# A decoder trunk on eight cores: the first layer's down weights get a bf16 copy between their third and fourth fetch

**Trace summary.** How to read it: one execution, slowest core, us unless ns; L and a number is a source line. 1 busy time by engine, 2 the same in 40 slices (tenths; PEclk the granted TensorE clock), 3 DMA queues, 4 the chain that set the end, 5 groups by cost and what they waited for, 6 DMA issues and landing times.

```text
span 1652.0 us, 35140 instructions; the slowest of 8 cores (1639.1 to 1652.0 us)
## 1 busy us (share of the span) xinstructions
PE 1585.9 (96%) x11831; PEld 978.1 (59%) x11831; DVE 998.0 (60%) x2125; ACT 619.8 (38%) x1160; POOL 452.5 (27%) x773
## 2 busy tenths in 40 slices
PE   5899999999999999999998999999899999999998
PEld 3454446766657665566564757656564477676443
DVE  6765655765558776565545564588676477664333
ACT  3834324544236543242323342244442365422100
POOL 6342122221223223331323322243343322222110
PEclk9999999999999999999999999999899999999999
DMA  9798899969959989978799868589898756355541
GB/s 202 160 161 134 158 149 193 162 103 176 171 113 205 156 178 166 198 181 197 205 199 210 153 124 160 129 183 184 170 206 192 164 143 142 110 172 177 180 157 74
DMA packets 76526, 272.36 MB, mean 165 GB/s; under 512 B 8656, under 2 KB 10352, under 8 KB 76320
## 3 DMA queue, kind: packets, MB, share of 16 engines
q0 software_dynamic: 56800, 204.50, 65.7%
q1 hardware_dynamic: 13120, 47.74, 8.7%
q10 hardware_dynamic: 6432, 17.88, 2.9%
HBM read 374.36 MB, written 44.60 MB: 254 GB/s over the span
## 4 chain that ended last, share of the span: by engine, by line
PE 87%; DMA 6%; ACT 2%; issue 2%; DVE 2%; POOL 1%; ACTq 0%; DVEq 0%; POOLq 0%; SPq 0%
PE bank L1065 36%; PE bank L1085 18%; PE bank L790 11%; PE bank L1125 7%; PE bank L1156 3%; PE bank L1207 3%; DMA wt<-wall 2%; PE bank L781 1%; PE bank L939 1%; DMA X<-tb 1%; DMA X<-sin 1%; PE bank L1004 1%; DMA sts<-X 1%; DMA nks<-p 1%; PE bank L1019 0%
## 5 line engine op out<-in xcount | busy, mean ns | idle before, releaser
L1065 PE MATMUL bank<-hT,wt 128*128 128x264 bf16 (+3 forms) x4224 | 672.5, 315 | 4.9 <-DVE hT L784 2.3
L1065 PEld LDWEIGHTS bank<-hT,wt 128*128 128x128 bf16 x4224 | 408.4, 98 | 222.7 <-issue 10.1
L1085 PE MATMUL bank<-wt,af 128*128 128x512 bf16 x1452 | 326.0, 380 | 7.5 <-DMA wt<-wall 3.5
L649 POOL DMA_DIRECT2D wt<-wall x284 | 161.3, 570 | 614.9 <-PE bank L1065 194.2
L1069 ACT ACTIVATE ft<-bank 128x320 f32<-128x320 f32 (+3 forms) x264 | 122.4, 465 | 410.2 <-PE bank L1065 388.0
L1070 DVE SCALAR_TENSOR_TENSOR ft<-ft,bank 128x320 f32<-128x320 f32 (+3 forms) x264 | 137.2, 521 | 196.3 <-ACT ft L1069 195.6
L1085 PEld LDWEIGHTS bank<-wt,af 128*128 128x128 bf16 x1452 | 139.8, 98 | 171.5 <-issue 12.8
L1091 DVE SCALAR_TENSOR_TENSOR X<-bank,X 128x512 f32<-128x512 f32 (+1 forms) x140 | 93.1, 666 | 151.1 <-PE bank L1085 148.8
L1071 DVE TENSOR_TENSOR af<-ft,bank 128x320 bf16<-128x320 f32 (+3 forms) x264 | 137.5, 521 | 51.0 <-PE bank L1065 34.5
L662 POOL TENSOR_TENSOR st<-st,mhalf 128x1 f32<-128x1 f32 (+5 forms) x153 | 130.4, 853 | 19.5 <-DVE mask L692 0.2
L775 ACT ACTIVATE hb<-X 128x1024 bf16<-128x1024 f32 x68 | 71.8, 1057 | 153.9 <-DVE X L1091 60.1
(11 more groups left out here) (213 smaller groups left out, 1676.0 us busy)
## 6 DMA issues: line engine op xcount, KB each, us to landing
wt<-wall POOLq DMA_DIRECT2D x260, 512.0 KB, 9.5
wt<-wsc POOLq DMA_DIRECT2D x104, 512.0 KB, 6.1
wsc<-wt SPq DMA_DIRECT2D x44, 512.0 KB, 9.4
X<-xin SPq DMA_DIRECT2D x18, 512.0 KB, 10.2
wt<-wall POOLq DMA_DIRECT2D x24, 384.0 KB, 7.5
y<-X ACTq DMA_DIRECT2D x16, 512.0 KB, 8.3
X<-sin SPq DMA_DIRECT2D x16, 512.0 KB, 9.2
sts<-X ACTq DMA_DIRECT2D x16, 512.0 KB, 7.7
```

The costliest lines, as they stand in the source:

```text
L649: S.op("pool", lambda e: e.dma_start(out=b.ap[:, 0:cols], in_=wall[g][:, 0:cols]), w=[b], dma=b, nbytes=512 * cols, lead=lead, prio=prio)
L1065: i = e.matmul(b.ap[:, 0:n], lhsT=w.ap[:, o + k * 128:o + k * 128 + 128], rhs=hT[st.par][:, k, lo:lo + n], start=(k == 0), stop=(k == 7))
L1085: i = e.matmul(b.ap[0:n], lhsT=act[k].ap[:, st.sl(blk)], rhs=w[k // 4].ap[:, (k % 4) * 512:(k % 4) * 512 + 512], start=(k == 0), stop=(k = ...
```

**Old kernel.**

| | before |
|---|---|
| median of 3 runs | 1653.05 us |
| profiled execution, its own time | 1653.56 us |
| span of its slowest core (all cores 1639.1 to 1652.0) | 1652.0 us |
| PE busy | 1585.9 us (96%) |
| PE's share of the chain that ended last | 87% (DMA 6%) |
| PE's longest wait on a DMA: L1306 for X<-sin, between 800 and 1300 us | 4.1 us, once |
| PE's waits on a weight load: L1085 for wt<-wall | 3.5 us, once |
| fetches of wt from wall / from wsc, stores to wsc | 284 / 112 / 48 |
| DMA from HBM read, written | 374.36 MB, 44.60 MB |

**Computes.**

```
D_MODEL = 1024
D_FF = 2816
...
def _ffn(x, g, w_gate, w_up, w_down):
    h = _rms(x, g)
    return x + (jax.nn.silu(h @ w_gate) * (h @ w_up)) @ w_down
...
for l in range(DEPTH):          # DEPTH = 2
    ...                         # mixer of layer l
    xp = _ffn(xp, norm_ffn[l], w_gate[l], w_up[l], w_down[l])
    xs = _ffn(xs, norm_ffn[l], w_gate[l], w_up[l], w_down[l])
```

**Change tried.** The first layer's twelve down tiles join `KEEP`. At their third fetch (stage C) the buffer is also stored to `wsc`, and at the fourth (stage D) they are read from there.

```
+THIRD = ["d0_%d%d%d" % (kg, h, k) for kg in range(2) for h in range(2) for k in range(3)]
-KEEP = FIRST + (["o0%d%d" % (h, k) for h in range(2) for k in range(2)] + ["gu0_%d" % j for j in range(2, 22, 5)]
+KEEP = FIRST + THIRD + (["o0%d%d" % (h, k) for h in range(2) for k in range(2)] + ["gu0_%d" % j for j in range(2, 22, 5)]
         + ["gu1_%d" % j for j in range(0, 22, 2)] + ["gu1_21"] + ["d1_%d%d%d" % (kg, h, k) for kg in range(2) for h in range(2) for k in range(3)])
...
-            if seen[name] == (1 if name in FIRST else 2) and name in KEEP:
+            if seen[name] == (1 if name in FIRST else 3 if name in THIRD else 2) and name in KEEP:
                 kept[name] = k = Buf("kept " + name)
                 S.op("sp", lambda e: e.dma_start(out=wsc[g][:, 0:cols], in_=b.ap[:, 0:cols]), r=[b], w=[k], dma=Second(b), nbytes=256 * cols, lead=lead - 0.1)
```

**After the run.** Run time went down by 0.54%.

The changed kernel takes 1643.84 us, against 1653.05 us before. This is the median of five runs, four of them between 1641.55 and 1643.88 us; the fifth, in which a die ran at a clearly lower clock, took 1931.5 us, and such runs are left out of every comparison here. The ratio to the kernel before on the same chip is 0.9946, with a 95% interval of 0.9933 to 0.9958: 0.5% faster, about 9 us.

What follows compares the result with a forecast made beforehand. The prediction took TensorE to bound the kernel almost everywhere. Its terms, -3.4 for the wait, -1.5 for lighter traffic and +0.5, summed to about -4.4 us, giving 1648.7 us, range 1642 to 1657 us.

Steps and rivals of the forecast that it cites:

- the stores would be free: Third pass, 950 to 1100 us: the twelve stores fit into free DMA time and cost nothing to one microsecond.
- the one visible wait on a weight load: Fourth pass, loads issued 1056 to 1320 us: a down projection waits 3.5 us; the change should remove 3.4 us.
- The second gain: Fourth pass, 1150 to 1200 us: lighter DMA traffic may give back 1 to 2 us of TensorE idle, clock included.
- The risk: Behind the third pass: reordering by a few microseconds either way; strongest adverse case 1658 us; slower by over 0.2%: 0.21.

**Why the prediction was right on the way and the place, and half as large.**

**The main cause.** Before, the second half of the last down projection of the fourth pass waited for its weights near 1300 us, 3.1 to 5.2 us on seven of the eight cores, and TensorE's granted clock fell in or right behind that wait. Between two common points around it the cores took 153.0 us in the mean, and 147.2 us after. Waiting made 3.8 us of that in the mean, and the matmuls that ran at a lowered clock behind the wait 1.9 us more: 5.7 of 5.8 us. On one core it was a wait of 4.7 us and 2.5 us behind it; on the one core whose wait was 1.5 us the clock did not fall, and it gained 2.2 us only. With just the three tiles of that wait read from the copy, and the order of instructions held to that of the kernel before, the kernel took 0.9947 of the time before (0.9929 to 0.9964), as much as with the full change (0.9946).

**The way it came about has two halves, and either alone brings most of the gain.** The change makes twelve transfers smaller, and it makes the list scheduler put the instructions in a new order. With the order held to the old one and the twelve tiles read from the copy the ratio was 0.9936 (0.9910 to 0.9961). In the new order with the twelve tiles read as float32 it was 0.9950 (0.9926 to 0.9975), though three of its seven runs took 1652.5 to 1655.4 us, where the kernel before took 1651.9 to 1661.7 us beside them; why these three were long is open. The account is one of time to spare at the last tile, on one core of each kernel: old order and float32, issued 14.0 us ahead of need and 18.5 us to land, a wait of 4.7 us; old order and copy, issued 14.3 us ahead (1291.19 + 9.66 - 1286.6 us) and at most 11.0 us to land, no wait; new order and float32, 19.0 us ahead and 20.1 us to land, a wait of 1.4 us; new order and copy, 18.9 us ahead and 13.8 us to land, no wait. Why the new order issues earlier is only read from the traces: GpSimd's issue of these loads follows the matmuls of the output projection that free the weight buffers, and PE reaches those earlier relative to the down projection.

**Step by step.** The forecast was 1648.7 us, 4.4 us less than before; the change brought about 9 us (1653.05 to 1643.84 us), inside the range of 1642 to 1657 us, which was wide enough for twice the forecast gain. The prediction held that the stores would be free: right, with the stores alone the kernel took 0.9983 of the time before (0.9967 to 1.0000). It held that the one visible wait on a weight load would go: right, it is gone on all eight cores. It sized that term at 3.4 us, the difference of two median landings (9.5 and 6.1 us), and this is the step that failed: the stretch around the wait became 5.8 us shorter in the mean. First, it read the wait on one core (3.5 us), where on four others it was 4.6 to 5.2 us. Second, it took from the row only the idle time; the fall of the clock, 1.7 to 2.6 us more on the seven cores on which it fell, was not in the sum, though it had been seen and named for another wait at 1150 us. Third, medians of all loads were the wrong measure: in the burst in which these loads stand the last tile took 15.2 to 18.9 us from the float32 weights and, in the same order, 5.2 to 15.7 us from the copy.

**The second gain**, 1 to 2 us from lighter traffic around 1150 us, isn't shown. The stretch ahead of the main one, between loads 7500 and 8390 of PE (about 1068 to 1166 us), took 97.3 us in the mean of the cores after and 97.3 us in the old order with all twelve tiles from the copy; it took 98.7 us before, 98.6 us in the new order with the float32 source and 98.3 us with three tiles from the copy. That would fit, but with the stores alone, where all twelve are read as float32, it took 97.8 us. One profiled execution of each stands behind these figures, and single cores lie up to 5 us above the others there, with a late load of sample states: without the slowest core of the kernel before (101.9 us) its mean would be 98.2 us. From the first load to number 7500, too, the cores were 0.9 us faster after the change (1057.1 against 1058.0 us), in an unchanged order; the cause is open.

**The risk** that a reordering by the scheduler would cost a few microseconds did not come true; the reordering was a gain by itself, which the prediction had not seen. The forecast's direction doesn't rest on it: in the old order the copy alone gave 0.9936.

Behind the wait on one core of the kernel before, TensorE was granted 0.50 of its clock from 1301 to 1307 us, the lower of two levels; 0.78 and 0.88 in the stretches of 10 us around it are mixtures of the two. The Trainium skill, "TensorE: Matmul & The Clock Gate", section "Part 1: The HAM clock gate", tells of these two levels, 2.4 GHz when busy and 1.2 GHz after idle time; the trace agrees, with a fall in or behind the waits of 3.1 to 5.2 us and none behind the one of 1.5 us.

**What to carry to other kernels.**

A wait of the engine that bounds the kernel has to be read on every core and together with the granted clock behind it: here 4.7 us of waiting stood for 7.2 us of time on one core, and 3.8 us for 5.7 us in the mean of eight. For a transfer that is late, compare the time from issue to need with the landing time in that same burst, not with the median of its kind; a few microseconds on either side, by an earlier issue or by fewer bytes, then bring most of the gain, and doing both brings it once. Where the order of instructions follows from modelled durations, an experiment that holds the order and one that holds the bytes are both needed before the gain is put down to either.

**What the runs showed of the hardware that was not expected.**

The clock did not fall behind every wait at this place. It stayed at 1.00 behind waits of 1.5 us (kernel before), 1.0 and 1.4 us (new order, float32), 1.7 to 1.9 us (old order, copy of twelve or of three tiles) and 2.3 us (stores alone), and fell with each of the waits of 3.1 to 5.8 us in the kernel before and with the stores alone. The length of a wait alone does not settle it: elsewhere with the stores alone, a wait of 2.3 us for state loads was followed by a stretch at 0.50 on one core (1111 to 1114 us), and a wait as long on another core (near 1102 us) by a clock of 1.00. So shortening a wait of 3 to 5 us to 1 or 1.5 us brought most of what its removal brings: the new order with the float32 source still had waits of 1.0 and 1.4 us on two cores, and its stretch was 148.2 us in the mean against 147.2 us with none.

Landing times in a burst are far from the median: the last of the three tiles, 384 KB, took 15.2 to 18.9 us from the float32 weights on the eight cores of the kernel before and 14.3 to 20.1 us in the new order, where the median of the 512 KB loads over the kernel before is 9.5 us.
